# Six pieces of a depthwise convolution moved from two GLA stages into the attention loop

## The chip, the cores and the metric

The kernel runs on one core of a Trainium2 chip. The metric is the device time of one execution in microseconds. TensorE (PE), VectorE (DVE), ScalarE (ACT) and SyncE (SP, here the queue that loads weights) work in parallel, each through its own list of instructions in order; semaphores tie the lists together.

## The reference

The reference is a stack of two networks over 256 tokens of width 1024, in float32. The change touches only the first one, whose layers mix attention, a gated linear attention (GLA, run in both directions) and a convolution module:

```python
def _conv_module(glu, p):
    a, g = jnp.split(glu, 2, axis=-1)
    y = a * jax.nn.sigmoid(g)
    pad = CONV_WIDTH // 2
    y = lax.conv_general_dilated(y, p['conv_w_dw'].astype(y.dtype), (1,), [(pad, pad)],
                                 dimension_numbers=('NWC', 'WIO', 'NWC'),
                                 feature_group_count=CONV_CH) + p['conv_b_dw']
    y = jax.nn.silu(_layernorm(y, p['conv_ln_g'], p['conv_ln_b']))
    return y @ p['w_conv_o']

def _merge(o_att, o_gla, r, glu, gates, p):
    ...
    y_conv = _conv_module(glu, p)
    g_att, g_gla, g_conv = jnp.split(jax.nn.sigmoid(gates), N_BRANCH, axis=-1)
    return (g_att * y_att + g_gla * y_gla + g_conv * y_conv) @ p['w_out']
```

`CONV_WIDTH` is 31 and `CONV_CH` is 1024. The convolution is depthwise, so each of the 1024 channels needs 31 multiply-adds over the tokens. Two layers run over a context stream and a latent stream; the second layer's context stream needs only its keys, values and states. That leaves three passes with a convolution.

## The kernel before, in words

Activations lie with the channels on the partitions: 8 chunks (`KC`) of 128 channels by 256 tokens. A float32 matrix product is made of three matmuls on split operands, high by high, high by low and low by high. All weights come as one stream of 512 KB loads through three slots. For each load SyncE starts the transfer to `w_raw`, ScalarE rounds it to `w_hi` (L1053, two halves), VectorE makes `w_lo` = `w_raw` - `w_hi` (L1623), and TensorE may use the load only when `w_lo` is there (24 matmuls, L492 to L494 or L520 to L523). When VectorE has made `w_lo`, the slot's next transfer may start. ScalarE evacuates every result bank of TensorE.

The order of the work is written out by hand in each engine's own list. On VectorE, `evac()` makes the `w_lo` that are due (`lows_for`), `ahead` makes some earlier, `unit` does VectorE's part of one unit of weights.

The convolution runs on VectorE. `convolve(l, piece, y0)` does one of 24 pieces (`CONV_PIECES`): 5 taps for a pair of chunks, that is 10 instructions at L1800, each a multiply-add over 128x256 that alternates between the two chunks; a pair's first piece has two instructions more (L1793, bias and first tap). `pieces` is an iterator over the 24, and wherever the list says `convolve(l, next(pieces), y0)` the next one is done. So a call that is missing makes every later call do an earlier piece, and what is left over is spread evenly over the attention loop:

```python
fill = spread(attention_fill(l, s), len(items))
last = spread([("conv", p) for p in pieces], len(items))
attention(items, float(DH) ** -0.5, probs, True, [f + p for f, p in zip(fill, last)], lambda u: unit(l, u, y0))
```

The attention of the first pass (context) has 8 items, one a head; that of the other two passes (latent) has 16, two a head. For item j, VectorE takes the maximum of the scores (`top`, L1814 and L1819), normalises item j-1 (L1829, L1832), makes the low part of the output of item j-3 (`low`, L1840), and then runs item j's units and its pieces of convolution. ScalarE's exponential of item j (L1232) waits for `top(j)`; its copy of the output (`a_hi`, L1246) comes behind that exponential in its list, and VectorE's `low` waits for it. TensorE does for item j the scores (L649), the transposes of item j-2 (L658, which wait for VectorE's normalising) and the values of item j-3 (L670), and then item j's units. The convolution is needed only when the attention loop is over.

Of the kernel before, what the change touches and what calls it, by code (L numbers as in the profile page):

```python
# [203 lines left out]
def program(nc, stream, first_in, rows_in, crow_in, ada_in, xt_in, cvec_in, vec1_in, vec2_in, glr_in, a2_in, const1_in, const2_in, small2_in, mask_in, out):  # L204
# [5 lines left out]
    with ExitStack() as ctx:  # L210
# [127 lines left out]
        def v1(l, name, c=0):  # L338
            at = VEC1[name][0] + c
            return vec1[:, l, at:at + 1]  # L340
# [114 lines left out]
        def _(pe):  # L455
# [89 lines left out]
            def first_sums(g):  # L545

                _, k = FIRST_GROUPS[g]
                pe.wait_ge(sems["part_ready"], 2 * g + 2)
                o = bank()
                for c in range(k):  # L550
                    for st, part in enumerate(first_parts[g]):
                        at_col = 2 * c + st
                        mm = pe.matmul(o[:, at_col:at_col + 1], part[:, c * P:(c + 1) * P], c1("mean1024")[:, 0:1],
                                       start=True, stop=True)
                done(mm)
# [84 lines left out]
            def attention(items, p_tile, pt_tile, fill, run):  # L640

                def scores(j):
                    qs, keys, _, _ = items[j]
                    if j >= 2:

                        pe.wait_ge(sems["p_ready"], at.value("p_ready", n.at("p_ready") + j - 1))
                    w = 2 * S // len(qs)
                    for g, q in enumerate(qs):
                        mm = pe.matmul(aux[j % 2][:, g * w:(g + 1) * w], q, keys, start=True, stop=True)  # L649
                    mm.then_inc(sems["s_done"], 1)  # L650
# [10 lines left out]
                def values(j):  # L661
                    qs, _, vs, rows = items[j]
                    pe.wait_ge(sems["pt_ready"], pt0 + j + 1)
                    if j >= 1:

                        pe.wait_ge(sems["o_ready"], at.up("o_ready"))
                    per = 4 // len(qs)
                    for g in range(len(qs)):
                        for k in range(per):
                            mm = pe.matmul(aux[3][rows[0]:rows[1], g * P:(g + 1) * P], vs[k], pt_tile[:, j % 2, g * per + k, :],  # L670
                                           start=k == 0, stop=k == per - 1)
                    mm.then_inc(sems["o_done"], 1)
# [935 lines left out]
        def _(dve):  # L1608
# [22 lines left out]
            def ahead(k):  # L1631

                lows(tile_at[n.at("lin_evac")] // TILES + SLOTS - 1 + k)

            def evac(k=1):

                lows_for(k)
                return at.up("lin_evac", k)
# [148 lines left out]
            def convolve(l, piece, y0):  # L1787

                q, part = divmod(piece, PARTS)
                if part == 0:  # L1790
                    dve.wait_ge(sems["y_ready"], y0 + 2 * q + 2)
                    for c in (2 * q, 2 * q + 1):
                        dve.tensor_scalar(CV[:, c, :], YP[:, c, 0:S], v1(l, "conv_w", c * TAPS), v1(l, "conv_b", c),  # L1793
                                          ALU.mult, ALU.add).then_inc(sems["dve_step"], 1)
                        n.up("dve_step")

                for tap in range(1 + part * PIECE, 1 + (part + 1) * PIECE):
                    for c in (2 * q, 2 * q + 1):
                        dve.wait_ge(sems["dve_step"], n.at("dve_step") - 1)
                        dve.scalar_tensor_tensor(CV[:, c, :], YP[:, c, tap:tap + S], v1(l, "conv_w", c * TAPS + tap), CV[:, c, :],  # L1800
                                                 ALU.mult, ALU.add).then_inc(sems["dve_step"], 1)
                        n.up("dve_step")
# [67 lines left out]
            def unit(l, u, y0=None):  # L1870
                kind, c = u
                if kind == "conv":
                    convolve(l, c, y0)
                elif kind == "go":
                    dve.wait_ge(sems["lin_evac"], evac())
                    dve.tensor_tensor(M[:, c, :], M[:, c, :], y_buf[:, c % 2, :], ALU.mult).then_inc(sems["m_ready"], 1)
                    n.up("m_ready")
                else:
                    evac(2 if kind == "vg" else 1)
                    if kind == "ada":  # L1880
                        pending.append((c[0], c[1], n.at("lin_evac")))
# [18 lines left out]
            def scans(beside=None):  # L1900

                for d in range(2):
                    dve.wait_ge(sems["ln_ready"], at.up("ln_ready"))
                    zd = Z[:, d * GH:(d + 1) * GH, :]
                    step(dve.scalar_tensor_tensor(zd, zd, 0.0, B[:, d * GH:(d + 1) * GH, :], ALU.min, ALU.subtract))
                    for h in range(GH):
                        src, dst = Z[:, d * GH + h, :], B[:, d * GH + h, :]
                        if d == 1:
                            src, dst = src[:, ::-1], dst[:, ::-1]
                        ins = dve.tensor_tensor_scan(dst, src, src, 0.0, ALU.add, ALU.bypass)  # L1910
                        if beside and h % 2 == 0:
                            beside(2 * d + h // 2)
                step(ins)
# [125 lines left out]
            for turn, (l, s) in enumerate(PASSES):  # L2039
# [56 lines left out]
                    y0, pieces = n.at("y_ready"), iter(range(CONV_PIECES))  # L2096
# [24 lines left out]
                    for c in range(2, GH):  # L2121
                        unit(l, ("qg", c))
                    ahead(1)
                    convolve(l, next(pieces), y0)
                    scans(lambda c: unit(l, ("vg", c)))
                    gla(l, s)
                    for _ in range(4):
                        convolve(l, next(pieces), y0)

                    def query(c):  # L2130
                        evac()
                        if c in key_fill(l, s):
                            unit(l, key_fill(l, s)[c])
                    evac(KVH)
                    convolve(l, next(pieces), y0)
                    query(0)
                    query(1)
                    inverse(aux[0], ROWS, name="row_ready")
# [373 lines left out]
```

## Time and profile before

| | |
|---|---|
| time, median of 3 runs | 3132.82 us (3130.75 to 3135.74) |
| the profiled execution, its own time | 3132.82 us |
| its span, from the first to the last instruction | 3131.0 us |
| mean granted clock of TensorE | 0.952 of full |
| convolution, L1800 | 720 instructions, 291.0 us busy on VectorE |
| `w_lo`, L1623 | 720 instructions, 875.9 us busy on VectorE |
| `w_hi`, L1053 | 1446 instructions, 827.5 us busy on ScalarE |

The 720 instructions at L1800 are 3 passes by 24 pieces by 10. Of the 24 pieces of a pass, 9 stand ahead of the scans of the GLA, 5 between the end of the GLA and the first query, one behind the fourth query and 9 in the attention loop. A window's row gives busy time and number of instructions of PE, PEld, DVE, ACT and POOL, then the granted clock of TensorE as a share of full speed, and the DMA share with its GB/s. In a timeline, a bracket is the idle time of that engine ahead of the instruction, with what ended it.

### The profile page before, as it was taken

The numbers are of one execution on the slowest core, as the hardware profiler recorded it, in microseconds if no ns is written. First come the engines' busy times: TensorE is split into PE (matmuls) and PEld (weight loads), VectorE is DVE, ScalarE is ACT, GpSimd is POOL, SyncE is SP. The second block draws the span as 40 slices with busy tenths as digits, with TensorE's granted clock in tenths as the row PEclk, the third lists the DMA queues.
The fourth block names the chain that finished last, engine by engine and source line by source line (L and its number), as shares of the span: only waits on it lengthen the run. The fifth ranks groups of instructions, "written<-read, shape, count | busy, mean of one in ns | idle before, by whom it ended". The sixth has DMA issues, their size and how long they took to land.

```text
span 3131.0 us, 56569 instructions
## 1 busy us (share of the span) xinstructions
PE 2893.9 (92%) x21460; PEld 2742.6 (88%) x21460; DVE 2204.3 (70%) x3787; ACT 1515.2 (48%) x3106; POOL 0.2 (0%) x4
## 2 busy tenths in 40 slices
PE   8998989899899999989988899898999889998998
PEld 7998889799889878989978898788998779986998
DVE  6876677577789877866657898867666665565655
ACT  3544345444555434545555553454554455445554
POOL 0000000000000000000000000000000000000000
PEclk8999989899999989989989999898999899998999
DMA  7443434388543233435533423335453325541455
GB/s 258 145 151 98 132 124 153 120 278 266 190 145 118 95 107 125 150 111 178 182 99 117 145 88 102 108 122 186 150 180 115 108 81 183 169 141 35 162 182 167
DMA packets 123166, 451.11 MB, mean 144 GB/s; under 512 B 13728, under 2 KB 15776, under 8 KB 122192
## 3 DMA queue, kind: packets, MB, share of 16 engines
q1 hardware_dynamic: 108704, 393.35, 38.6%
q10 hardware_dynamic: 14256, 54.86, 5.1%
q8 instruction: 149, 2.44, 0.3%
q14 instruction: 57, 0.47, 0.1%
HBM read 447.10 MB, written 1.05 MB: 143 GB/s over the span
## 4 chain that ended last, share of the span: by engine, by line
PE 65%; DVE 23%; ACT 6%; DMA 3%; issue 3%; SPq 0%; ACTq 0%; DVEq 0%
PE lin L492 16%; PE lin L493 15%; PE lin L494 15%; DVE w_lo L1623 5%; DVE arena L1800 5%; PE lin L542 2%; PE aux L605 2%; ACT w_hi L1053 2%; DVE rstd L1648 2%; PE aux L741 1%; PE aux L670 1%; PE aux L596 1%; PE aux L649 1%; PE lin L505 1%; DMA w_raw<-in_stream 1%
## 5 line engine op out<-in xcount | busy, mean ns | idle before, releaser
L1623 DVE TENSOR_TENSOR w_lo<-w_raw,w_hi 128x1024 fp32r<-128x1024 f32 x720 | 875.9, 1223 | 380.1 <-ACT w_hi L1053 374.3
L492 PE MATMUL lin<-h_hi,w_hi 128*128 128x256 f32 x3584 | 1038.5, 290 | 36.5 <-DVE w_lo L1623 33.8
L493 PE MATMUL lin<-h_lo,w_hi 128*128 128x256 f32 x3584 | 1024.0, 286 | 0.0
L494 PE MATMUL lin<-h_hi,w_lo 128*128 128x256 f32 x3584 | 1023.3, 286 | 0.0
L1053 ACT ACTIVATE w_hi<-w_raw 128x512 fp32r<-128x512 f32 x1446 | 827.5, 623 | 148.3 <-PE lin L492 89.0
L492 PEld LDWEIGHTS lin<-h_hi,w_hi 128*128 128x128 f32 x3584 | 698.3, 195 | 48.1 <-issue 23.6
L493 PEld LDWEIGHTS lin<-h_lo,w_hi 128*128 128x128 f32 x3584 | 698.8, 195 | 0.4
L494 PEld LDWEIGHTS lin<-h_hi,w_lo 128*128 128x128 f32 x3584 | 697.8, 195 | 0.0
L492 PE MATMUL lin<-s_hi,w_hi 128*128 128x256 f32 x1392 | 407.0, 292 | 10.6 <-DVE w_lo L1623 7.2
L493 PE MATMUL lin<-s_lo,w_hi 128*128 128x256 f32 x1392 | 400.2, 287 | 0.0
L494 PE MATMUL lin<-s_hi,w_lo 128*128 128x256 f32 x1392 | 399.9, 287 | 0.0
L1800 DVE SCALAR_TENSOR_TENSOR arena<-arena,vec 128x256 f32<-128x256 f32 x720 | 291.0, 488 | 0.0
L492 PEld LDWEIGHTS lin<-s_hi,w_hi 128*128 128x128 f32 x1392 | 273.5, 196 | 18.3 <-issue 9.5
L493 PEld LDWEIGHTS lin<-s_lo,w_hi 128*128 128x128 f32 x1392 | 274.1, 197 | 0.8 <-issue 0.5
L494 PEld LDWEIGHTS lin<-s_hi,w_lo 128*128 128x128 f32 x1392 | 273.7, 197 | 0.0
L542 PEld LDWEIGHTS lin<-cvec,a_raw 128*128 128x128 f32 x928 | 119.1, 206 | 11.5 <-DMA a_raw<-in_ada 8.8
L1648 DVE RECIPROCAL rstd<-std 128x256 f32<-128x256 f32 (+1 forms) x34 | 59.4, 1748 | 96.4 <-ACT std L1082 96.4
L542 PE MATMUL lin<-cvec,a_raw 128*128 128x2 f32 x928 | 116.9, 257 | 7.2 <-DMA a_raw<-in_ada 7.2
L1201 ACT ACTIVATE gate_buf<-lin 128x256 f32<-128x256 f32 x110 | 42.2, 384 | 162.6 <-PE lin L494 136.3
L520 PE MATMUL lin<-w_hi,h_hi 128*128 128x256 f32 x320 | 94.6, 296 | 17.5 <-DVE w_lo L1623 17.3
L1203 ACT ACTIVATE y_buf<-lin 128x256 f32<-128x256 f32 x110 | 42.0, 382 | 132.4 <-PE lin L494 132.4
L505 PE MATMUL lin<-h_hi,w_hi 128*128 128x256 f32 x256 | 78.3, 306 | 22.5 <-DVE h_lo L1670 12.3
(270 smaller groups left out, 3965.9 us busy)
## 6 DMA issues: line engine op xcount, KB each, us to landing
w_raw<-in_stream SPq DMA_DIRECT2D x723, 512.0 KB, 3.4
a_raw<-in_ada ACTq DMA_DIRECT2D x58, 512.0 KB, 3.4
arena<-in_rows ACTq DMA_DIRECT2D x38, 512.0 KB, 5.5
arena<-in_first SPq DMA_DIRECT2D x2, 2048.0 KB, 19.4
X<-in_tokens SPq DMA_DIRECT2D x2, 1024.0 KB, 14.4
s_f<-in_ada SPq DMA_DIRECT2D x4, 512.0 KB, 10.6
arena<-in_ada SPq DMA_DIRECT2D x4, 512.0 KB, 17.4
arena<-in_const ACTq DMA_DIRECT2D x1, 1856.0 KB, 8.7
```

The costliest lines, as they stand in the source:

```text
L492: used(pe.matmul(o, whi, hi[:, k, :], start=k == 0, stop=False), first)
L493: pe.matmul(o, whi, lo[:, k, :], start=False, stop=False)
L494: mm = pe.matmul(o, wlo, hi[:, k, :], start=False, stop=k == kcs - 1)
L505: mm = pe.matmul(o[:, 0:S], whi, h_hi[:, k, :], start=k == 0, stop=False)
L520: mm = pe.matmul(o[:, 0:2 * P], xhi, whi, start=k == 0, stop=False)
L542: mm = pe.matmul(o[:, 0:2], w[:, k, :], cvec[:, k, :], start=k == 0, stop=k == KC - 1)
L605: mm = pe.matmul(aux[1][:, 0:S], c1("mean1024"), squares[:, k, :], start=k == 0, stop=k == KC - 1)
L1053: act.activation(w_hi[:, slot, part], w_raw[:, slot, part], ACT.Copy).then_inc(sems["hi_ready"], 1)
L1201: moved(act.activation(gate_buf[:, c % 2, :], o[:, 0:S], ACT.Silu))
L1623: dve.tensor_tensor(w_lo[:, m % SLOTS, :], w_raw[:, m % SLOTS, :], w_hi[:, m % SLOTS, :].bitcast(F32), ALU.subtract).then_inc(sems["lo_rea ...
L1648: step(dve.reciprocal(r, std[0:rows, slot, :]))
L1800: dve.scalar_tensor_tensor(CV[:, c, :], YP[:, c, tap:tap + S], v1(l, "conv_w", c * TAPS + tap), CV[:, c, :], ALU.mult, ALU.add).then_inc(s ...
```

## The change

Six calls of `convolve` are taken out of VectorE's list in each of the three passes: one just ahead of the scans, four right behind the GLA, and one between the keys' evacuation and the first query. No other line changes.

```diff
                     ahead(1)
-                    convolve(l, next(pieces), y0)
                     scans(lambda c: unit(l, ("vg", c)))
                     gla(l, s)
-                    for _ in range(4):
-                        convolve(l, next(pieces), y0)
 
                     def query(c):
                         evac()
                         if c in key_fill(l, s):
                             unit(l, key_fill(l, s)[c])
                     evac(KVH)
-                    convolve(l, next(pieces), y0)
                     query(0)
```

The iterator then has 15 pieces left for the attention loop and not 9. In the first pass the 8 items had 2, 1, 1, 1, 1, 1, 1, 1 pieces and now have 2, 2, 2, 2, 2, 2, 2, 1. In the other two, items 0, 1, 3, 5, 7, 8, 10, 12 and 14 of 16 had one piece; now items 0 to 14 have one each. TensorE's and ScalarE's lists are the same.

VectorE's list ahead of the scans (L1905 and L1910), first pass; L1800 is the convolution:

```order
 L1800 SCALAR_TENSOR_TENSOR arena<-arena,vec 128x256 x10
 L1623 TENSOR_TENSOR w_lo<-w_raw,w_hi 128x1024 x3
-L1800 SCALAR_TENSOR_TENSOR arena<-arena,vec 128x256 x10
 L1905 SCALAR_TENSOR_TENSOR arena<-arena 128x1024
 L1910 SCALAR_TENSOR_TENSOR arena<-arena 128x256
```

One piece of ten is gone, and the scans follow the weights' low parts directly.

VectorE's list behind the first GLA; L1867 is the GLA's last row, L1648 belongs to the norm of the keys:

```order
 L1867 SCALAR_TENSOR_TENSOR mod<-mod,vec 128x16
 L1867 SCALAR_TENSOR_TENSOR mod<-mod,vec 128x12
-L1800 SCALAR_TENSOR_TENSOR arena<-arena,vec 128x256 x30
-L1793 TENSOR_SCALAR arena<-arena,vec 128x256 x2
-L1800 SCALAR_TENSOR_TENSOR arena<-arena,vec 128x256 x10
-L1623 TENSOR_TENSOR w_lo<-w_raw,w_hi 128x1024 x2
-L1800 SCALAR_TENSOR_TENSOR arena<-arena,vec 128x256 x10
-L1623 TENSOR_TENSOR w_lo<-w_raw,w_hi 128x1024 x2
+L1623 TENSOR_TENSOR w_lo<-w_raw,w_hi 128x1024 x4
 L1648 RECIPROCAL rstd<-std 16x256
```

The four low parts now come first, with no convolution ahead of them or between them.

VectorE's list in the attention loop of the first pass, from item 2's normalising to item 3's maximum:

```order
 L1832 TENSOR_SCALAR arena<-arena,small 128x256 x2
 L1623 TENSOR_TENSOR w_lo<-w_raw,w_hi 128x1024 x2
-L1793 TENSOR_SCALAR arena<-arena,vec 128x256 x2
-L1800 SCALAR_TENSOR_TENSOR arena<-arena,vec 128x256 x10
+L1800 SCALAR_TENSOR_TENSOR arena<-arena,vec 128x256 x20
 L1814 TENSOR_REDUCE small<-aux 128x2
 L1819 TENSOR_SCALAR small<-small 128x2
```

Item 2 now has two pieces of convolution ahead of the next item's maximum (L1814), where it had one; the pair of L1793 has moved to item 1 and a second pair to item 4.

## Rows read from the trace of the kernel before

**Rows 1.** the page, busy time of each engine with its share and instructions
```profile
PE 2893.9 (92%) x21460; PEld 2742.6 (88%) x21460; DVE 2204.3 (70%) x3787; ACT 1515.2 (48%) x3106; POOL 0.2 (0%) x4
```

**Rows 2.** timeline of TensorE behind the first GLA: start, length, instruction, [idle before]
```profile
297.55 0.28 PE L493 MATMUL lin<-h_lo,w_hi 128*128 128x256 f32 x1
297.67 0.28 PE L494 MATMUL lin<-h_hi,w_lo 128*128 128x256 f32 x1
303.13 0.56 PE L492 MATMUL lin<-h_hi,w_hi 128*128 128x256 f32 x1 [5.19 <-DVE w_lo L1623]
303.49 0.42 PE L493 MATMUL lin<-h_lo,w_hi 128*128 128x256 f32 x1
303.70 0.41 PE L494 MATMUL lin<-h_hi,w_lo 128*128 128x256 f32 x1
```

**Rows 3.** timeline of VectorE and ScalarE at the same place
```profile
285.27 11.97 DVE L1800 SCALAR_TENSOR_TENSOR arena<-arena,vec 128x256 f32<-128x256 f32 x30
...
301.75 2.37 DVE L1623 TENSOR_TENSOR w_lo<-w_raw,w_hi 128x1024 fp32r<-128x1024 f32 x2
...
295.38 1.14 ACT L1053 ACTIVATE w_hi<-w_raw 128x512 fp32r<-128x512 f32 x2
```

**Rows 4.** windows behind the GLA, first, second and third pass: busy time, clock
```profile
303.00:308.00 5.00, 4.87 (x23) 4.90 (x24) 5.00 (x12) 0.00 (x0) 0.00 (x0) 0.50 0.62 208
1030.00:1060.00 30.00, 29.47 (x179) 25.62 (x180) 25.48 (x57) 15.11 (x28) 0.00 (x0) 1.00 0.21 67
1869.00:1899.00 30.00, 29.50 (x179) 25.66 (x180) 25.45 (x57) 15.11 (x28) 0.00 (x0) 1.00 0.22 68
```

**Rows 5.** timeline ahead of the scans, first and third pass
```profile
140.67 1.14 ACT L1053 ACTIVATE w_hi<-w_raw 128x512 fp32r<-128x512 f32 x2
...
142.67 1.20 DVE L1623 TENSOR_TENSOR w_lo<-w_raw,w_hi 128x1024 fp32r<-128x1024 f32 x1
...
143.93 0.38 PE L520 MATMUL lin<-w_hi,h_hi 128*128 128x256 f32 x1 [3.23 <-DVE w_lo L1623]
...
1762.30 1.14 ACT L1053 ACTIVATE w_hi<-w_raw 128x512 fp32r<-128x512 f32 x2
...
1764.29 1.20 DVE L1623 TENSOR_TENSOR w_lo<-w_raw,w_hi 128x1024 fp32r<-128x1024 f32 x1
```

**Rows 6.** windows, the attention of the three passes: engines busy, clock, DMA
```profile
378.38:456.24 77.86, 69.27 (x515) 66.49 (x513) 65.16 (x156) 32.33 (x91) 0.00 (x0) 0.91 0.42 136
1125.87:1226.50 100.63, 95.86 (x677) 86.16 (x677) 75.96 (x187) 40.74 (x110) 0.00 (x0) 0.92 0.36 121
1965.19:2059.96 94.77, 87.04 (x614) 76.85 (x613) 75.78 (x187) 40.70 (x106) 0.00 (x0) 0.93 0.33 106
```

**Rows 7.** timeline of VectorE in the first attention, pieces of the convolution
```profile
384.71 8.01 DVE L1800 SCALAR_TENSOR_TENSOR arena<-arena,vec 128x256 f32<-128x256 f32 x20
...
395.62 4.04 DVE L1800 SCALAR_TENSOR_TENSOR arena<-arena,vec 128x256 f32<-128x256 f32 x10
...
404.02 0.73 DVE L1793 TENSOR_SCALAR arena<-arena,vec 128x256 f32<-128x256 f32 x2
```

**Rows 8.** waits of VectorE, first attention, 392.63 to 442.2: total, times, longest
```profile
DVE a_lo L1840 <- ACT a_hi L1246: 2.6, 4, 0.7
DVE w_lo L1623 <- ACT w_hi L1053: 2.1, 2, 1.5
```

**Rows 9.** waits of VectorE, second attention, 1144.3 to 1217.6
```profile
DVE a_lo L1840 <- ACT a_hi L1246: 5.1, 12, 0.4
DVE small L1814 <- PE aux L649: 4.4, 4, 1.4
DVE M L1876 <- ACT y_buf L1286: 1.3, 1, 1.3
```

**Rows 10.** waits of VectorE, third attention, 1982 to 2052.2
```profile
DVE a_lo L1840 <- ACT a_hi L1246: 5.8, 12, 1.2
DVE w_lo L1623 <- ACT w_hi L1053: 3.8, 1, 3.8
```

## The prediction

> **What bounds the kernel now.** I read the page first: TensorE is busy 92% of the span and VectorE 70% [rows 1]. These are averages over very different stages, so the answer lies at the two ends of the move. I looked there at the timeline of TensorE with its idle times, then at VectorE's and ScalarE's, and at last at VectorE's waits inside the attention loop.
>
> Behind the first pass's GLA, TensorE waits 5.19 us for a `w_lo` and then runs slowly: two of its matmuls start 0.21 us apart (303.49 and 303.70), where they had been 0.12 us apart (297.55 and 297.67) [rows 2]. The `w_hi` that this `w_lo` needs was there at 295.38 + 1.14 = 296.5. VectorE made the `w_lo` only at 301.75, because it was in the convolution from 285.27 on [rows 3]. So here the convolution is the path. In the second and third pass it is not: in the 30 us behind the GLA, TensorE is busy 29.47 and 29.50 us at full clock [rows 4].
>
> In the attention loops TensorE looks like the bound. But VectorE is busy 65.16, 75.96 and 75.78 us of 77.86, 100.63 and 94.77 [rows 6], and a good part of the rest it cannot use: it is the wait for ScalarE's `a_hi`, 2.6, 5.1 and 5.8 us in the middle of the loops [rows 8 to 10]. That wait is a way there and back. VectorE makes the maximum of item j, ScalarE takes the exponential of item j and then, in its own order, the copy of item j-3, and VectorE's `low` waits for that copy, however early TensorE was. What more work can displace are the waits that TensorE causes, directly or through ScalarE, and they are small. The two engines are close to balanced, and the attention loop is where six pieces go.
>
> **Price of a piece.** Twenty instructions take 8.01 us and ten take 4.04 [rows 7], so ten more behind others cost 8.01 - 4.04 = 3.97 us. One pair at L1793 (0.73 us, taken as 0.7) moves with them in each pass [rows 7]. Six pieces are 6 x 3.97 + 0.7 = 24.5 us a pass, 73.5 us in three. The kernel's total work stays the same.
>
> **What is gained.**
> - Behind the first GLA the two `w_lo` come as soon as their `w_hi` are there. The first then runs from 296.5 to about 297.7, and TensorE's last matmul ahead of the wait starts at 297.67. The 5.19 us go, and so does the half clock behind it (granted 0.50, the lower level of 1.2 GHz, from 303 to 308 [rows 4]): 24 matmuls x (0.21 - 0.12) = 2.2 us. Together 7.4 us. What is late next is TensorE itself.
> - The same four pieces and the fifth in the second and third pass: 0. TensorE has no wait there that they cause. If that reading is wrong, the cost is bounded by the 0.5 us a pass that TensorE is idle in those windows [rows 4].
> - The piece ahead of the scans: TensorE waits 3.23 us for a `w_lo` that starts at 142.67. Its `w_hi` ends at 140.67 + 1.14 = 141.81, so VectorE is late by 0.86 us and ScalarE, which sets the rest, by 2.4. In the third pass it is 1764.29 - (1762.30 + 1.14) = 0.85 us [rows 5]; the second reads the same. Three times 0.86 is 2.6 us, and ScalarE is late next.
> - Four transfers of weights may start some us earlier. TensorE waits for none of them now, so I count 0.
>
> The gain is 10.0 us. Its bounds are 7.4 (if the scans' start is held by something else) and 10.0 + 3 x 2.4 = 17 (if the whole of the other wait went as well).
>
> **What is lost.** In the attention loop a piece stands at the end of an item's work, ahead of the next item's maximum. Behind it, in VectorE's list, wait the next maximum (so ScalarE's exponential), the normalising (so TensorE's transposes) and the `w_lo` (so TensorE's matmuls). TensorE can run one item ahead and no more, since its transposes of item j-2 need VectorE's normalising. The loops therefore grow by the added work, less the waits that it displaces:
> - first pass: 24.5 less the 2.1 us of waits for `w_hi` [rows 8] = 22.4;
> - second: 24.5 less 4.4 (scores, L649) and 1.3 (`y_buf`) [rows 9] = 18.8;
> - third: 24.5 less 3.8 (`w_hi`) and 0.7, by which the longest `a_hi` wait of 1.2 stands above the usual 5.1/12 = 0.4 [rows 9, 10], = 20.0.
>
> That is 61.2 us. The `a_hi` waits stay by the argument above. If they were displaced too, 2.6 + 5.1 + 5.1 = 12.8 us less would be lost. The first item's waits stay, since no piece is added ahead of them: the first pass has two pieces in item 0 now and then. The loop's last items keep their one piece, so the tail is the same.
>
> **The clock.** TensorE gets idle time of the size of a piece's 4 us, spread over 18 items. The trace has the price of such a wait behind the first GLA: a stretch at half clock that costs 2.2 us. In the attention it falls into time in which TensorE is ahead anyway, so most of it is covered. I take half of one such stretch in each pass as not covered: 3 x 1.1 = 3.3 us. The bounds are 0 and, with all 18, 18 x 2.2 = 40.
>
> **The sum.** +61.2 - 10.0 + 3.3 = +54.5 us. The profiled execution's own time is 3132.82 us (span 3131.0 and 1.8 around it), the same as the median of the runs. So the forecast is 3132.8 + 54.5 = 3187 us.
>
> **Rivals.**
> - *Half clock makes TensorE the bound in the attention.* VectorE's short items then find TensorE late. For it: in the attention loops the mean granted clock is 0.91 to 0.93 even now [rows 6], against 1.00 behind the second GLA [rows 4], so small waits already bring it down. Against it: a TensorE that is late has no idle time, and comes back to 1.00. Price: half of the 40 us in place of the 3.3, so -10.0 + 61.2 + 20 = +71 us, 3204 us; with all of it +91, 3224.
>   By the trace a wait of 5.19 us was followed by half clock. The Trainium skill's page "TensorE: Matmul & The Clock Gate", section "HAM oscillation — how this bites in real kernels", describes just this in a loop: each wait for data makes the next group start at half rate, every time round. By it all 18 waits would be paid for, and this rival's upper time would be the likely one; the rows of before show it for one wait.
> - *The `a_hi` waits are displaced too*, because ScalarE is idle more than half of the loop. Then 54.5 - 12.8 = +42, 3174 us; and if ever more of the loop's first and last waits went, down to the floor. The floor is VectorE's work: 73.5 us less all its idle time in the three windows, (77.86 - 65.16) + (100.63 - 75.96) + (94.77 - 75.78) = 56.4, is +17.1, less 10.0 is +7, 3140 us.
> - *TensorE alone bounds the loops, and the pieces are hidden there.* It is busy 69 to 96 us of these windows, more than VectorE in each [rows 6], and in the middle of the second loop it waits for nobody. Then only the gain is left: -10.0 us, 3123 us, faster. It decides if VectorE can take in 63.5 us or more of the 73.5 without becoming late. It has 56.4 us of idle time in all, and 12.8 of that is the way through ScalarE. So this needs more free time than there is.
> - *The gain is larger*, if an earlier `w_lo` pulls the chain behind it along: at most 7 us more, which stays inside the range.
>
> **How the numbers follow.** The forecast's own range, +38 to +64 us, is 3171 to 3197: its low end is 61.2 - 12.8 - 10.0 = +38, its high end 73.5 - 10.0 = +63.5 with no wait displaced. I give it 0.68. Half clock as the bound, 3197 to 3224: 0.18. Between the floor and the forecast, 3140 to 3171: 0.10. The pieces hidden, 3123: 0.02, and 0.02 for a result close to the floor that cannot be told from no change. A change below 0.2% (6 us) cannot be told from none. Hence faster 0.02, same 0.02, slower 0.96. The range for 8 in 10 is 3166 to 3210: below it lie the floor and most of the third case, above it the upper part of the clock case.
>
> **What would show it.** Right, step by step: no wait of TensorE for `w_lo` behind the first GLA, and clock 1.00 there; about 2.4 us in place of 3.23 ahead of the scans; attention loops of about 101, 120 and 116 us in place of 77.86, 100.63 and 94.77; VectorE's waits there down to those for `a_hi`; TensorE waiting for L1832 in most items, and its clock in the loops below 0.9. The forecast is wrong if the `a_hi` waits shrink (too high), if VectorE waits for TensorE's scores or for `w_hi` although it has more to do (too low: the clock), or if the second and third pass gain behind the GLA.

## The result, and the profile after

The changed kernel takes 3183.02 us in the median (3180.16 to 3187.21, 4 runs), the kernel before 3134.28 us (3130.75 to 3140.36, 4 runs). The ratio is 1.0161, with a 95% interval of 1.0147 to 1.0174: it is slower by some 50 us. (The ratio draws on more executions than the medians, 21 of the changed kernel from 3178.84 to 3190.05 us, so it is not their quotient.) The forecast was 3187 us (+54.5 us), the range 3166 to 3210. The profiled execution has a span of 3181.5 us, 50.5 more than before.

The page of the changed kernel: busy times, then the chain that ended last by engine and by line.

```profile
PE 2914.0 (92%) x21460; PEld 2756.3 (87%) x21460; DVE 2204.8 (69%) x3787; ACT 1511.5 (48%) x3106; POOL 0.2 (0%) x4
...
PE 60%; DVE 26%; ACT 7%; DMA 4%; issue 3%; SPq 0%; DVEq 0%; ACTq 0%
PE lin L492 14%; PE lin L493 14%; PE lin L494 14%; DVE arena L1800 8%; DVE w_lo L1623 5%; PE aux L605 2%; DMA w_raw<-in_stream 2%; ACT w_hi L1053 2%; DVE rstd L1648 2%; PE lin L542 2%; PE aux L741 1%; PE aux L596 1%; DVE small L1814 1%; PE lin L505 1%; ACT arena L1232 1%
```

The same chain in the kernel before:

```profile
PE 65%; DVE 23%; ACT 6%; DMA 3%; issue 3%; SPq 0%; ACTq 0%; DVEq 0%
PE lin L492 16%; PE lin L493 15%; PE lin L494 15%; DVE w_lo L1623 5%; DVE arena L1800 5%; PE lin L542 2%; PE aux L605 2%; ACT w_hi L1053 2%; DVE rstd L1648 2%; PE aux L741 1%; PE aux L670 1%; PE aux L596 1%; PE aux L649 1%; PE lin L505 1%; DMA w_raw<-in_stream 1%
```

VectorE's busy time is what it was (2204.8 us; before 2204.3), since no work was added. But in the chain that ended last, VectorE has risen from 23% to 26% and the convolution's line L1800 now stands there with 8%, where it had 5%. TensorE's busy time grew by 20 us with the same 21460 instructions [rows 1]; its mean granted clock over the span fell from 0.952 to 0.946. The averages show little more; the stages tell it.

I cut both spans at the same nine instructions: the first matmul of each GLA's output (L761), where the GLA's last stage begins for TensorE, the start of each attention loop (L1814 of item 0) and its end (start of L2171 before, of L2167 after).

| stretch, us | before | after | difference |
|---|---|---|---|
| start to the end of the first GLA | 285.03 | 284.07 | -0.96 |
| from there to the first attention loop | 93.35 | 84.16 | -9.19 |
| first loop (8 items) | 77.85 | 101.75 | +23.90 |
| to the end of the second GLA | 574.31 | 573.98 | -0.33 |
| from there to the second loop | 95.34 | 95.40 | +0.06 |
| second loop (16 items) | 100.61 | 118.51 | +17.90 |
| to the end of the third GLA | 643.01 | 641.90 | -1.11 |
| from there to the third loop | 95.69 | 95.68 | -0.01 |
| third loop (16 items) | 94.76 | 115.49 | +20.73 |
| the rest | 1071.05 | 1070.60 | -0.45 |

The loops cost 62.5 us, everything else gives back 12.0. Each column is one execution. The first stretch, in which the two kernels differ by one piece, varies more from one execution to another than the table's 0.96 us: with the lists of the kernel before it took 285.03 us here, 284.32 in loop6 and 288.99 in out_first_before (experiments below). So the differences of about 1 us in the long stretches say nothing by themselves; those of the loops and of the stretch behind the first GLA are well above what other executions show there.

VectorE's timeline behind the first GLA, after (start, length, instruction, idle before); it answers to [rows 3]:

```profile
284.32 1.23 DVE L1623 TENSOR_TENSOR w_lo<-w_raw,w_hi 128x1024 fp32r<-128x1024 f32 x1
295.61 1.23 DVE L1623 TENSOR_TENSOR w_lo<-w_raw,w_hi 128x1024 fp32r<-128x1024 f32 x1 [10.07 <-ACT w_hi L1053]
298.49 1.23 DVE L1623 TENSOR_TENSOR w_lo<-w_raw,w_hi 128x1024 fp32r<-128x1024 f32 x1 [1.65 <-ACT w_hi L1053]
```

TensorE's timeline ahead of the scans of the three passes, after, for [rows 5]:

```profile
142.99 0.39 PE L520 MATMUL lin<-w_hi,h_hi 128*128 128x256 f32 x1 [2.44 <-DVE w_lo L1623]
...
941.46 0.39 PE L520 MATMUL lin<-w_hi,h_hi 128*128 128x256 f32 x1 [2.44 <-DVE w_lo L1623]
...
1795.24 0.39 PE L520 MATMUL lin<-w_hi,h_hi 128*128 128x256 f32 x1 [2.44 <-DVE w_lo L1623]
```

The windows behind the three GLAs, after (busy PE, PEld, DVE, ACT, POOL, granted clock, DMA share, GB/s), for [rows 4]:

```profile
301.00:306.00 5.00, 5.00 (x38) 4.04 (x38) 1.23 (x1) 2.20 (x7) 0.00 (x0) 1.00 0.91 297
1043.50:1073.50 30.00, 29.54 (x180) 25.69 (x181) 5.14 (x5) 15.11 (x28) 0.00 (x0) 1.00 0.21 70
1899.30:1929.30 30.00, 29.52 (x180) 25.68 (x181) 5.16 (x5) 15.10 (x28) 0.00 (x0) 1.00 0.22 71
```

The `w_lo` that TensorE had waited 5.19 us for [rows 2] now starts at 295.61, as soon as ScalarE's `w_hi` is there, and VectorE waits for it. TensorE is busy through, at clock 1.00. Ahead of the scans TensorE's wait is 2.44 us in each pass, from 3.23, 3.24 and 3.23. Behind the second and third GLA VectorE is busy 5.1 us of 30 where it was busy 25.5, and TensorE's 29.5 us are the same.

The windows of the three attention loops, after, for [rows 6]:

```profile
368.23:469.99 101.76, 76.63 (x515) 70.97 (x513) 89.44 (x218) 30.54 (x91) 0.00 (x0) 0.81 0.32 104
1139.37:1257.88 118.51, 104.63 (x677) 92.46 (x677) 99.86 (x248) 40.57 (x110) 0.00 (x0) 0.86 0.29 103
1995.46:2110.95 115.49, 96.79 (x614) 84.39 (x613) 100.05 (x249) 39.74 (x106) 0.00 (x0) 0.86 0.26 87
```

The waits (total, times, longest), after: VectorE's in the middle of the first, second and third loop, for [rows 8 to 10], and in the last two lines TensorE's in the whole of the first loop:

```profile
DVE a_lo L1840 <- ACT a_hi L1246: 2.6, 4, 0.6
DVE w_lo L1623 <- ACT w_hi L1053: 0.5, 1, 0.5
...
DVE a_lo L1840 <- ACT a_hi L1246: 5.0, 12, 0.4
...
DVE a_lo L1840 <- ACT a_hi L1246: 5.1, 12, 0.4
...
PE aux L658 <- DVE arena L1832: 21.9, 7, 5.3
PE aux L670 <- DVE a_lo L1840: 2.0, 3, 1.0
```

VectorE's busy time in the loops rose by 24.3, 23.9 and 24.3 us. In the middle of the loops its waits for `a_hi` are 2.6, 5.0 and 5.1 us, from 2.6, 5.1 and 5.8; all the others there, 2.1 + 5.7 + 3.8 = 11.6 us before [rows 8 to 10], are down to 0.5. TensorE waits 21.9 us in the first loop for VectorE's normalising (L1832), in 7 items of 8; in the second and third it waits 11.3 and 16.8 us, in 6 and 8 items of 16. Before, these waits were 4.3, 3.2 and 5.7 us.

### The profile page after: what moved, and what is told of

It reads as the page before. It is cut to its first block, busy times and chain, and to the rows that moved or that the text cites. A ratio compares the mean times of both kernels' runs of the same rounds, so it can differ in the third digit from the quotient of the medians.

```text
span 3181.5 us, 56569 instructions
## 1 busy us (share of the span) xinstructions
PE 2914.0 (92%) x21460; PEld 2756.3 (87%) x21460; DVE 2204.8 (69%) x3787; ACT 1511.5 (48%) x3106; POOL 0.2 (0%) x4
## 3 DMA queue, kind: packets, MB, share of 16 engines
q8 instruction: 149, 2.44, 0.3%
## 4 chain that ended last, share of the span: by engine, by line
PE 60%; DVE 26%; ACT 7%; DMA 4%; issue 3%; SPq 0%; DVEq 0%; ACTq 0%
PE lin L492 14%; PE lin L493 14%; PE lin L494 14%; DVE arena L1800 8%; DVE w_lo L1623 5%; PE aux L605 2%; DMA w_raw<-in_stream 2%; ACT w_hi L1053 2%; DVE rstd L1648 2%; PE lin L542 2%; PE aux L741 1%; PE aux L596 1%; DVE small L1814 1%; PE lin L505 1%; ACT arena L1232 1%
## 5 line engine op out<-in xcount | busy, mean ns | idle before, releaser
L1623 DVE TENSOR_TENSOR w_lo<-w_raw,w_hi 128x1024 fp32r<-128x1024 f32 x720 | 874.9, 1221 | 429.5 <-ACT w_hi L1053 423.6
L492 PE MATMUL lin<-h_hi,w_hi 128*128 128x256 f32 x3584 | 1041.1, 290 | 31.4 <-DVE w_lo L1623 28.1
L1800 DVE SCALAR_TENSOR_TENSOR arena<-arena,vec 128x256 f32<-128x256 f32 x720 | 290.7, 479 | 0.0
L1648 DVE RECIPROCAL rstd<-std 128x256 f32<-128x256 f32 (+1 forms) x34 | 59.4, 1748 | 97.6 <-ACT std L1082 97.6
L1232 ACT ACTIVATE arena<-aux,small 128x512 f32<-128x512 f32 (+1 forms) x48 | 29.5, 615 | 189.7 <-DVE small L1819 189.7
```

The lines of the kernel that those rows point to most:

```text
L492: used(pe.matmul(o, whi, hi[:, k, :], start=k == 0, stop=False), first)
L1232: ins = act.activation(p_tile[:, j % 2, g * w:(g + 1) * w], src[:, g * w:(g + 1) * w], ACT.Exp, scale=1.0 if scale is None else scale, bia ...
L1623: dve.tensor_tensor(w_lo[:, m % SLOTS, :], w_raw[:, m % SLOTS, :], w_hi[:, m % SLOTS, :].bitcast(F32), ALU.subtract).then_inc(sems["lo_rea ...
L1648: step(dve.reciprocal(r, std[0:rows, slot, :]))
```

## The experiments

The theory, A: the gain belongs to the places that the pieces leave and is one stall, its half clock and 0.8 us ahead of each scan; the price belongs to the loops, where VectorE is the bound as soon as a piece is added, and every piece costs its length less the waits that it displaces. The rivals: the clock of TensorE makes a part of the price; the convolution costs the same wherever it stands; the `a_hi` waits are not what they seem.

Ratios are to the kernel before on the same chip, with 95% intervals.

**The six pieces left out (drop6).** The changed kernel, with this in the attention loop:

```diff
-                    last = spread([("conv", p) for p in pieces], len(items))
+                    last = spread([("conv", p) for p in pieces if p not in (9, 10, 11, 13, 14, 15)], len(items))
```

> The changed kernel, but the six moved pieces of each pass are not computed at all (taps 46 to 60 and 66 to 80 of the list of 120 tap steps of a pass: pieces 9, 10, 11, 13, 14, 15), so the convolution lacks them. This leaves the move's gain and takes away its price. Theory A (the loops grow because VectorE is the bound there, the gain lies ahead of them): the loops are back at about 78, 101 and 95 us, and the time is 10 to 13 us below the kernel before, ratio 0.996 to 0.997, about 3123 us. Rival 1 (part of the growth is TensorE's clock, or a delay that comes with the earlier start and not with the pieces): the loops stay above 80, 103 and 97 us, and the time is within 5 us of the kernel before or above it. Rival 2 (the pieces behind the second and third GLA were on the path after all): more than 18 us below.

Ratio 0.9964 (0.9951 to 0.9978): 11 us faster than the kernel before. The loops take 77.11, 101.05 and 95.25 us, and the stretch behind the first GLA 84.17 us:

```profile
368.47:445.58 77.11, 69.09 (x515) 66.00 (x513) 65.66 (x158) 32.16 (x91) 0.00 (x0) 0.90 0.40 137
1121.14:1222.19 101.05, 95.79 (x677) 86.16 (x677) 76.56 (x189) 40.65 (x110) 0.00 (x0) 0.92 0.35 120
1960.48:2055.73 95.25, 87.37 (x614) 77.20 (x613) 76.62 (x189) 40.69 (x106) 0.00 (x0) 0.93 0.33 106
```

Busy times and clock are those of [rows 6] to within 0.9 us and 0.01. So the gain is there by itself, and the price goes with the pieces. Both rivals of this run fall.

**The low parts first (low_first).** The kernel before, first pass only:

```diff
-                    for _ in range(4):
-                        convolve(l, next(pieces), y0)
+                    for k in range(4):
+                        if turn == 0 and k == 3:
+                            lows(low_next[0] + 2)
+                        convolve(l, next(pieces), y0)
```

> The kernel before, with one edit in the first pass: behind the GLA the two low parts of the weights are made after the third of the four pieces of convolution and not after the fourth. Nothing goes into the attention. Theory A (the 5.19 us wait and the half clock behind it come only from the order of VectorE's list): the wait of TensorE falls to 0.7 us or less, the clock there stays 1.00, and the time is 6 to 8 us below the kernel before, 0.2%. Rival (the wait is the price of any convolution there): VectorE's waiting for the second high part delays the rest by 1 us and more, and the gain is below 3 us.

Ratio 0.9976 (0.9964 to 0.9989), 7.5 us faster. TensorE's wait in the timeline, and then the window behind it:

```profile
302.54 0.36 PE L492 MATMUL lin<-h_hi,w_hi 128*128 128x256 f32 x1 [0.57 <-DVE w_lo L1623]
```
```profile
303.00:308.00 5.00, 5.00 (x46) 5.00 (x45) 5.00 (x13) 2.59 (x7) 0.00 (x0) 1.00 0.68 210
```

The wait is 0.57 us, from 5.19 [rows 2], and the clock 1.00.

The stretch from the GLA to the loop is 86.41 us, from 93.35. Two instructions in another place in the list give most of what the whole change gives there, with the convolution still standing beside them. So the wait came from the order and not from the amount of work.

**The change in the first pass alone (first_only).** Each of the three deleted places got its calls back under `if turn > 0:`.

> The change in the first pass alone; the other two passes are as before. By the traces of the two kernels the first pass gains 0.9 us ahead of the scans and 9.2 us behind the GLA and loses 23.9 us in its attention. Theory A (each pass pays for itself): +14 us against the kernel before, ratio 1.0044, about 3147 us, second and third loop at 100.6 and 94.8 us. Rival (every pass costs a third of the whole 50 us, or the phase of the clock carries effects from one pass to the next): +17 us and more, and the later loops change by over 2 us.

Ratio 1.0044 (1.0027 to 1.0060), 3146.42 us, +13.8 us. The later loops are 100.68 and 94.55 us. The first loop:

```profile
370.25:471.99 101.74, 78.77 (x515) 72.96 (x513) 89.42 (x217) 30.51 (x91) 0.00 (x0) 0.77 0.32 104
```

It takes 101.74 us, where it takes 101.75 in the changed kernel. But the clock granted in it was 0.77 here and 0.81 there, and TensorE was busy 78.77 us against 76.63. TensorE was slower by 2 us and the loop took the same time to 0.01 us. In this pair the clock did not set the loop's length. The later loops are within 0.3 us of those before and the sum is the 14 us of A, so each pass pays for itself.

**ScalarE's copy ahead of its exponential (out_first_after, out_first_before).** On the changed kernel and on the kernel before:

```diff
+                    if high and j >= 3:
+                        move_output(j - 3)
                     if j < len(items):
                         soft(j)
                     if j == len(items) and not high:
                         warm()
-                    if j >= 3:
+                    if not high and j >= 3:
                         move_output(j - 3)
```

> The changed kernel; in ScalarE's list of the first network's attention the copy of the output of item j-3 stands ahead of the exponential of item j and not behind it. Theory A (VectorE's waits for that copy, 2.6, 5.0 and 5.1 us in the middle of the three loops, are the way through the exponential, and VectorE is the bound): these waits go, and the time falls by 9 to 14 us, ratio to the kernel before about 1.012. Rival (the copy waits for TensorE's values anyway, or the exponential and so the normalising come later by as much): the waits stay or turn up at the normalising, and the time is within 3 us of the changed kernel, ratio 1.016.

> The kernel before with ScalarE's copy of the output ahead of its exponential in the first network's attention, as in the run on the changed kernel. There it took 12 us off, with VectorE as the bound of the loops. Theory A (before the change the two engines are balanced in the loops, so VectorE's 13 us of waits for the copy are worth less): 0 to 6 us less than the kernel before, and VectorE's waits for TensorE grow in place of the ones that went. Rival (VectorE bounds the loops before as well): 10 us less or more.

On the changed kernel: ratio 1.0123 (1.0105 to 1.0141), 12 us less than the change alone. VectorE's waits in the middle of the first loop are down to one line (L1625 is here what L1623 was):

```profile
DVE w_lo L1625 <- ACT w_hi L1053: 0.8, 2, 0.5
```

No wait for `a_hi` is left there, nor in the middle of the two later loops, and the loops are 3.4, 6.9 and 4.9 us shorter. So the argument that these waits are a way through ScalarE's list holds, and VectorE is the bound after the change.

On the kernel before: ratio 0.9972 (0.9962 to 0.9981), 8.8 us faster, with loops of 75.19, 98.56 and 91.45 us. That is more than the 0 to 6 us expected by A and less than the rival's 10. So before the change VectorE's list already set a part of the loops' time, although TensorE was waiting little there. It did not set all of it: over the whole second loop the `a_hi` waits fell from 11.0 to 5.3 us, those for TensorE's scores (L649) grew from 6.3 to 11.2, and the loop got 2.1 us shorter. "Balanced" leaned to VectorE more than I had read.

**The pieces moved elsewhere (hidden).** The kernel before, with the piece ahead of the scans moved: in the first pass three pieces go into VectorE's waits at the end of the GLA and two stay behind it, in the other two passes the piece goes ahead of the norm of the keys. The piece behind the keys stays.

```diff
-                    convolve(l, next(pieces), y0)
                     scans(lambda c: unit(l, ("vg", c)))
-                    gla(l, s)
-                    for _ in range(4):
+                    gla(l, s, (lambda: convolve(l, next(pieces), y0)) if turn == 0 else None)
+                    for _ in range(2 if turn == 0 else 4):
                         convolve(l, next(pieces), y0)
...
-                place(STEPS - 2)
-                place(STEPS - 1)
+                for k in (2, 1):
+                    for _ in range(3 - k if beside else 0):
+                        beside()
+                    place(STEPS - k)
...
                     query(1)
+                    if turn > 0:
+                        convolve(l, next(pieces), y0)
                     inverse(aux[0], ROWS, name="row_ready")
```

> The kernel before with the same six pieces moved, but not into the attention. The piece ahead of the scans goes behind the GLA. First pass: three pieces in VectorE's waits at the end of the GLA (one ahead of the last but one placing of the GLA's matrix, two ahead of the last, where VectorE waited 4.98 and 8.86 us), two behind the GLA, one behind the keys. Second and third pass: four behind the GLA, one behind the keys, one ahead of the norm of the keys (VectorE waited 3.69 us there). The attention keeps its nine pieces. Theory A (the gain belongs to where the pieces leave, the loss to where they arrive): the whole gain of 10 to 12 us and no loss, ratio 0.996 to 0.997, loops at 78, 101 and 95 us. Rival (the convolution costs wherever it is put, since VectorE's work is the same): within 4 us of the kernel before.

Ratio 0.9955 (0.9938 to 0.9972), 14 us faster than the kernel before. VectorE at the end of the first GLA:

```profile
267.79 4.04 DVE L1800 SCALAR_TENSOR_TENSOR arena<-arena,vec 128x256 f32<-128x256 f32 x10
272.88 1.33 DVE L1964 COPY_PREDICATED arena<-masks,aux 128x512 f32<-128x512 uint8 x2 [1.04 <-PE aux L741]
274.11 7.99 DVE L1800 SCALAR_TENSOR_TENSOR arena<-arena,vec 128x256 f32<-128x256 f32 x20
283.07 1.33 DVE L1964 COPY_PREDICATED arena<-masks,aux 128x512 f32<-128x512 uint8 x2 [0.97 <-PE aux L748]
...
284.69 4.05 DVE L1800 SCALAR_TENSOR_TENSOR arena<-arena,vec 128x256 f32<-128x256 f32 x10
```

The pieces at 267.79 and 274.11 lie in what were waits of 4.98 and 8.86 us; 1.04 and 0.97 us of these are left. All 24 pieces are computed, the loops have their nine, and they take 75.13, 100.61 and 94.83 us. The first one is 2.7 us shorter than before without any change in it; its clock was 0.93, from 0.91 [rows 6], and the same nine pieces took 77.11 and 76.42 us in the runs above. TensorE's busy time in these four is 69.27, 69.09, 68.28 and 67.86 us, so its slower matmuls are 1.4 us of the 2.7; that the clock makes the whole shift is not shown, as the clock was lowest (0.90) in the loop of 77.11 us and not in the longest. The gain is above the 10 to 12 us expected, but its interval (9 to 19 us) holds them.

**With the copy first (hidden_out_first), and two pieces fewer in the first loop (hidden_more).** The first is `hidden` with ScalarE's edit. The second also moves two of the first loop's pieces, one ahead of the norm of the keys and one behind the sixth query.

> The two edits of the runs before this one together: the six pieces outside the attention, and ScalarE's copy of the output ahead of the exponential. Theory A: the gains add, 10 to 18 us below the kernel before, ratio 0.994 to 0.997, loops 0 to 3 us shorter each. Rival (without the copy's waits the phase of TensorE's clock eats the gain): not faster than the run with the pieces alone.

> As the run before, with two more pieces of the first pass taken out of its attention: one ahead of the norm of the keys (VectorE waited 6.04 us there) and one behind the sixth query (VectorE waited 3.90 us there). The first loop has 7 pieces in place of 9. Theory A (the first loop is balanced, so TensorE bounds it as soon as VectorE has less to do): the first loop gets 2 to 5 us shorter and not 8, and the whole kernel about as much. Rival (VectorE bounds it, each piece is worth 4 us): 7 us or more.

Ratios 0.9918 (0.9901 to 0.9935) and 0.9905 (0.9888 to 0.9921): 26 and 30 us faster than the kernel before. The gains add, and the rival of the first falls; the 26 us are more than the 10 to 18 that A had expected. In the second the first loop goes from 73.34 to 69.92 us, 3.4 us for two pieces and not 8, which fits A (2 to 5) and speaks against VectorE alone as the bound. The whole kernel's further gain of 2.5 us lies inside the two intervals. This version does all of the kernel's work and has the lowest median of all that ran, 3105.07 us, some 78 us below the changed kernel.

**Six and twelve pieces in a loop (loop6, loop12).** Three of nine left out on the kernel before, three of fifteen on the changed one:

```diff
+                    last = spread([("conv", p) for p in pieces if p not in (15, 16, 17)], len(items))
```
```diff
+                    last = spread([("conv", p) for p in pieces if p not in (9, 10, 11)], len(items))
```

> The kernel before, with three of the nine pieces of each attention loop not computed (pieces 15, 16, 17 are left out of the convolution), so 6 pieces are left in a loop. It asks what a piece is worth below the number that stands there before the change. Theory A (at nine pieces VectorE and TensorE are balanced, so below nine TensorE bounds the loop): the second loop, where TensorE had no wait in the middle, gets at most 4 us shorter (97 us or more), the first 3 to 6 (72 to 75), the third 3 to 6 (89 to 92). Rival (VectorE bounds the loops all the way, each piece is worth 4 us): 12 us each, 66, 89 and 83 us.

> The changed kernel, with three of the fifteen pieces of each loop not computed (pieces 9, 10, 11), so 12 are left. Theory A (VectorE bounds from the ninth piece on, less the waits that the first added pieces displace): first loop 87 to 90 us, second 106 to 109, third 102 to 105, that is 10 to 12 us below the changed kernel's 101.75, 118.5 and 115.5. Rival (the price comes from few badly placed pieces, or from the clock, which would turn on only with many): the first three added pieces cost under 6 us a loop and the last three the rest.

Ratios 0.9966 (0.9954 to 0.9979) and 1.0073 (1.0045 to 1.0101), and the loops' windows, first six pieces and then twelve:

```profile
377.52:445.44 67.92, 63.97 (x515) 61.53 (x513) 53.50 (x126) 32.32 (x91) 0.00 (x0) 1.00 0.46 156
1111.46:1209.76 98.30, 93.46 (x677) 84.58 (x677) 64.33 (x157) 41.21 (x110) 0.00 (x0) 0.94 0.37 124
1947.33:2042.54 95.21, 88.27 (x614) 78.40 (x613) 64.31 (x156) 40.51 (x106) 0.00 (x0) 0.92 0.32 106
...
370.04:459.00 88.96, 72.82 (x515) 68.38 (x513) 77.56 (x188) 30.98 (x91) 0.00 (x0) 0.87 0.37 119
1136.75:1242.49 105.74, 97.06 (x677) 85.80 (x677) 88.01 (x218) 40.67 (x110) 0.00 (x0) 0.92 0.35 115
1979.70:2086.63 106.93, 93.83 (x614) 83.06 (x613) 88.25 (x218) 40.65 (x106) 0.00 (x0) 0.86 0.28 94
```

| pieces in a loop | first loop | second | third |
|---|---|---|---|
| 6 | 67.92 | 98.30 | 95.21 |
| 9 (before) | 77.85 | 100.61 | 94.76 |
| 12 | 88.96 | 105.74 | 106.93 |
| 15 (after) | 101.75 | 118.51 | 115.49 |

Each row is one execution. That of loop6 took 3113.41 us where the median of its eight is 3121.72, that of loop12 3159.66 us where its three have 3153.09.

In the second loop the three steps cost 2.3, 5.1 and 12.8 us, that is 0.8, 1.7 and 4.3 us a piece, as the waits that it can displace run out: VectorE's idle time in that loop (its length less VectorE's busy time) is 34.0, 24.7, 17.7 and 18.7 us at 6, 9, 12 and 15 pieces. The third gives -0.5, 12.2 and 8.6, with idle times of 30.9, 19.0, 18.7 and 15.4. The first gives 9.9, 11.1 and 12.8, with 14.4, 12.7, 11.4 and 12.3: it had hardly anything to displace already at six to nine pieces, and here I missed: A had said 72 to 75 us at six. TensorE's clock is 1.00 in it at six pieces, and the two effects, less of VectorE and no half clock, are not told apart by this run. The third loop at six pieces, 95.21 us, is above A's 89 to 92 and far from the rival's 83. VectorE waits longer for TensorE's scores in it, 10.1 us where it is 2.2 at nine pieces, so there TensorE took over as the bound:

```profile
DVE small L1814 <- PE aux L649: 10.1, 5, 2.4
```
At twelve pieces the second loop is just below A's 106 to 109 and the third above its 102 to 105. The rival for twelve, that the first three added pieces cost under 6 us a loop, holds in the second loop alone.

## Why the prediction was right, and where it was not

- **What bounds where.** TensorE had hardly a wait in the loops, and yet they could not take the pieces in; VectorE's list was the bound. In the middle of the loops the 11.6 us of other waits went, to 0.5, and the `a_hi` waits stayed to 0.7 us. The edit of ScalarE's order on the changed kernel confirms the reason; on the kernel before it shows VectorE as a part of the bound.
- **The price of a piece.** 24.5 us a pass were forecast; VectorE's busy time rose by 24.3, 23.9 and 24.3.
- **The loops.** Forecast 22.4, 18.8 and 20.0 us, and 1.1 each for the clock. Measured 23.9, 17.9 and 20.7: 62.5 in all, against 61.2 + 3.3. Over the whole loops VectorE's idle time went from 12.7, 24.7 and 19.0 us to 12.3, 18.7 and 15.4. So 0.4, 6.0 and 3.5 us of waits were displaced, where the forecast had 2.1, 5.7 and 4.5 (its 0.7 in the last should be 1.2 - 0.4 = 0.8). In the first loop that step failed: over the whole loop the waits for `w_hi` fell from 2.7 to 1.2 us, but those for `a_hi` rose from 7.7 to 8.9, outside its middle.
- **Luck in the first loop.** The same nine pieces took 76.42 us in low_first and 75.13 in hidden. From there the growth to 101.75 is 25 to 27 us and not 23.9. That the forecast of 101 came so close rests in part on the execution that it started from.
- **The stall behind the first GLA.** Forecast 7.4 us, measured 9.2. This term was sized too small. The wait and its half clock are gone as described. What I left out comes 50 us later: in the kernel before TensorE ran at clock 0.53 from 356 to 363 us, and at the same place after at 0.76, in the windows below. The whole stretch, in the last three windows below, is 5.2 us of wait and 4.0 us of TensorE's busy time shorter (85.34 to 81.34, with the same 560 matmuls). In low_first, where TensorE still runs at clock 0.51 from 353.7 to 360.6 us, it is 86.41 us with TensorE busy 83.03. So some 2.3 of the 4.0 us belong to the half clock behind the stall and 1.7 to the later one. The four runs after, drop6, hidden and first_only, without the stall, have 84.1 to 84.2 us in this stretch, two others that keep it 93.28 (out_first_before) and 93.20 (loop6). So the 9.2 is no chance, though why the later half-clock stretch gets shorter as well I have not isolated.
- **Ahead of the scans.** Forecast 0.86 us each; TensorE's wait fell by 0.79, 0.80 and 0.79. The three stretches fell by 0.96, 0.33 and 1.11, but as said they vary by more than that from one execution to another.
- **Second and third pass behind the GLA.** Forecast 0, measured +0.06 and -0.01.
- **The clock.** The trace shows it below 0.9 in each loop, as forecast: 0.81, 0.86 and 0.86 after, 0.91 to 0.93 before [rows 6]. TensorE's busy time rose by 7.4, 8.8 and 9.8 us for the same instructions, 25.9 in all, and yet the loops grew by 10.0 us less than VectorE's busy time did. The loops are 1.3 us above the 61.2, so with the 3.3 us allowed for the clock the forecast was 2.0 too high; whether any of the 1.3 is the clock, the runs do not show. In the middle of the loops VectorE has 0.5 us of waits beside those for `a_hi`; only the end of the first loop is longer, item 7's maximum to the loop's end, 15.2 us from 14.1, with TensorE at 0.50 from 455 us on.
- **TensorE's waits.** The sign "waiting for L1832 in most items" held in the first loop alone, 7 items of 8, against 6 and 8 of 16 in the others.
- **The sum.** Growth of the span 62.5 - 9.2 - 2.4 - 0.4 = 50.5 us, against 54.5: too high by 1.8 (gain at the GLA), 2.0 (loops and clock) and some tenths.

The kernel before from 356 to 363 us, the changed one from 347 to 354 and at the end of its first loop, and then the stretch from the first GLA to the loop before, in low_first and after:

```profile
356.00:363.00 7.00, 6.14 (x26) 5.45 (x26) 1.72 (x5) 0.00 (x0) 0.00 (x0) 0.53 0.23 75
```
```profile
347.00:354.00 7.00, 6.14 (x31) 5.38 (x30) 1.91 (x5) 0.62 (x2) 0.00 (x0) 0.76 0.21 75
455.00:475.00 20.00, 12.90 (x55) 11.68 (x56) 10.37 (x28) 8.10 (x16) 0.00 (x0) 0.50 0.25 80
```
```profile
285.03:378.38 93.35, 85.34 (x560) 75.00 (x561) 68.53 (x136) 37.47 (x79) 0.00 (x0) 0.93 0.33 108
289.05:375.46 86.41, 83.03 (x560) 72.62 (x561) 68.45 (x136) 37.49 (x79) 0.00 (x0) 0.96 0.35 116
284.07:368.23 84.16, 81.34 (x560) 71.53 (x561) 48.26 (x84) 37.45 (x79) 0.00 (x0) 0.98 0.35 119
```

Of the rivals, the half clock as the bound (3204 us) had its sign, more half clock, and not its price. The Trainium skill's page "TensorE: Matmul & The Clock Gate", section "HAM oscillation — how this bites in real kernels", describes a loop in which each wait for data makes the next group start at half rate. This trace agrees in part: the clock fell in every loop, from 0.91 to 0.93 down to 0.81 to 0.86. But not every wait did it. TensorE waited 1.26 us for L1832 up to 395.71 us in the first loop, and the 7 us behind that had clock 1.00:

```profile
395.70:402.70 7.00, 6.99 (x56) 6.62 (x56) 6.45 (x13) 3.47 (x10) 0.00 (x0) 1.00 0.61 225
```

And the time did not follow, since in these loops most of TensorE's slow work lies in time in which it would wait for VectorE: 25.9 us more of it did not lengthen them beyond VectorE's added work.

The rival with the pieces hidden in the loops (3123 us) needed more free time than VectorE had, and they were not hidden: of 72.5 us of added work 10.0 were.

## What to carry to other kernels

Moving filler work of one engine changes two places, and each has its own answer: here a stall of 5 us is left and a loop without slack is entered. To see whether a loop can take it, add up the filling engine's free time in it and take off the waits that are a way through another engine's list; an engine with few waits beside it proves nothing. And where a stall is a matter of order, put the awaited instruction ahead of the filler (7.5 us from one small edit here), and put the filler where its engine already waits.

## What the runs showed of the hardware

More of TensorE's half clock cost nothing where VectorE was the bound. Two runs of the same loop at 0.77 and 0.81, with TensorE busy 78.77 and 76.63 us, took 101.74 and 101.75 us. With nine pieces, where TensorE is near the bound, the first loop took 75.13, 76.42, 77.11 and 77.85 us in four executions, at clocks of 0.93, 0.93, 0.90 and 0.91 (the third of them has two short instructions more). The half clock may have a part in that, which is not shown; but a spread of 2.7 us is more than some of the edits studied here are worth.
